# A two-table gather in a mixture-of-experts layer: the first table's gathers before all of the second's, and rows with a zero coefficient left out

### What is the reference?

```python
def peer_ffn(xn, w_query, sub_keys_1, sub_keys_2, expert_u, expert_v):
    ...
    v1, i1 = lax.top_k(s1, PEER_TOPK)
    v2, i2 = lax.top_k(s2, PEER_TOPK)
    ...
    sc, ci = lax.top_k(cand, PEER_TOPK)
    ...
    gate = jax.nn.softmax(sc.astype(jnp.float32), axis=-1).astype(xn.dtype)
    ...
    def block(args):
        xb, ib, gb = args
        u = jnp.take(expert_u, ib, axis=0)
        act = jax.nn.gelu(jnp.einsum('td,thkd->thk', xb, u), approximate=False)
        vv = jnp.take(expert_v, ib, axis=0)
        return jnp.einsum('thk,thkd->td', gb * act, vv)
    ...

x = x + mix
xn2 = rmsnorm(x, norm_ffn_g[layer])
x = x + peer_ffn(xn2, ...)
return rmsnorm(x, norm_final_g)
```

### What does the change do?

All 32 gathers of `expert_u` are issued first, then all 32 of `expert_v`; `choose(1)` moves ahead of the dots of group 0. The second table is gathered with indices of its own, `v_idx`: the expert's index, plus 16,384 where the coefficient is exactly 0.0. The gather has a bound of 16,383 and skips rows whose index is past it, so that the slot's partition keeps what it held, and TensorE multiplies that by zero. The products of `dot` go to the two halves of `xnT`, which is no longer read by then, and no longer over the gathered row.

```diff
--- before.py
+++ after.py
@@ -133,7 +133,9 @@
         total = after_window(2)
 
         spread = after_window(2 * TOPK * OWN).rearrange("p (g k t) -> p g k t", g=2, t=OWN)
-        idx = sb("idx", [P, 2, TOPK], U32)
+        idx, v_idx = sb("idx", [P, 2, TOPK], U32), sb("v_idx", [P, 2, TOPK], U32)
+        unused = after_window(TOPK)
+        products = [xnT[:, i * UC:(i + 1) * UC, :].rearrange("p k t -> p (k t)") for i in range(2)]
 
         ps = ctx.enter_context(nc.psum_tensor("ps", [P, 8, 512], F32))
         flat = ps[:, :, :].rearrange("p b n -> p (b n)")
@@ -169,9 +171,9 @@
         x1_ready, squared, sum_done, root_done, xn2_ready, xn2_turned, xn2T_ready, rep_done = (
             sem("x1_ready"), sem("squared"), sem("sum_done"), sem("root_done"),
             sem("xn2_ready"), sem("xn2_turned"), sem("xn2T_ready"), sem("rep_done"))
-        s_done, s_copied, soft_in, soft_out, idx_ready, acts_ready, spread_ready = (
+        s_done, s_copied, soft_in, soft_out, idx_ready, acts_ready, v_idx_ready, spread_ready = (
             sem("s_done"), sem("s_copied"), sem("soft_in"), sem("soft_out"), sem("idx_ready"), sem("acts_ready"),
-            sem("spread_ready"))
+            sem("v_idx_ready"), sem("spread_ready"))
         out_ready = sem("out_ready")
 
 
@@ -187,10 +189,10 @@
 
 
         def u_tile(g, k):
-            return WEIGHT_TILES + 2 * TOPK * g + k
+            return WEIGHT_TILES + TOPK * g + k
 
         def v_tile(g, k):
-            return u_tile(g, k) + TOPK
+            return u_tile(g, k) + 2 * TOPK
 
         def last_of(name):
 
@@ -204,11 +206,11 @@
             if before < WEIGHT_TILES:
                 eng.wait_ge(tile_used, before + 1)
                 return
-            g, k = divmod(before - WEIGHT_TILES, 2 * TOPK)
-            if k < TOPK:
-                eng.wait_ge(dotted, g * TOPK + k + 1)
+            m = before - WEIGHT_TILES
+            if m < 2 * TOPK:
+                eng.wait_ge(dotted, m + 1)
             else:
-                eng.wait_ge(summed, g * TOPK + k - TOPK + 1)
+                eng.wait_ge(summed, m - 2 * TOPK + 1)
 
         with nc.Block() as block:
 
@@ -240,16 +242,24 @@
                                           src.unsqueeze(3).broadcast_to([P, C, NH, OWN])).then_inc(gate_w_ready, 1)
 
                 for g in range(2):
-                    for table, tile in ((expert_u, u_tile), (expert_v, v_tile)):
-                        for k in range(TOPK):
-                            if tile is u_tile and k % HALF == 0:
-                                pool.wait_ge(idx_ready, 2 * g + k // HALF + 1)
-                            n = tile(g, k)
-                            free_slot(pool, n)
-                            pool.indirect_dma_start(
-                                ring[:, slot(n), :], None, table,
-                                bass.IndirectOffsetOnAxis(ap=idx[:, g, k:k + 1], axis=0))\
-                                .then_inc(gathered[slot(n)], 16)
+                    for k in range(TOPK):
+                        if k % HALF == 0:
+                            pool.wait_ge(idx_ready, 2 * g + k // HALF + 1)
+                        n = u_tile(g, k)
+                        free_slot(pool, n)
+                        pool.indirect_dma_start(
+                            ring[:, slot(n), :], None, expert_u,
+                            bass.IndirectOffsetOnAxis(ap=idx[:, g, k:k + 1], axis=0))\
+                            .then_inc(gathered[slot(n)], 16)
+                for g in range(2):
+                    pool.wait_ge(v_idx_ready, g + 1)
+                    for k in range(TOPK):
+                        n = v_tile(g, k)
+                        free_slot(pool, n)
+                        pool.indirect_dma_start(
+                            ring[:, slot(n), :], None, expert_v,
+                            bass.IndirectOffsetOnAxis(ap=v_idx[:, g, k:k + 1], axis=0),
+                            bounds_check=NK * NK - 1, oob_is_err=False).then_inc(gathered[slot(n)], 16)
 
             @block.tensor
             def _(pe):
@@ -521,13 +531,9 @@
                     act.wait_ge(s_done, g + 1)
                     nc.scalar.activation(scores[:, :, :].rearrange("p s n -> p (s n)"), ps[:, 7 - g, 0:2 * NK], ACT.Copy)\
                         .then_inc(s_copied, 1)
-                    if g == 0:
-                        act.wait_ge(soft_in, 1)
-                        nc.scalar.activation(gate[:, 0, :], gate[:, 0, :], ACT.Exp).then_inc(soft_out, 1)
+                    act.wait_ge(soft_in, g + 1)
+                    nc.scalar.activation(gate[:, g, :], gate[:, g, :], ACT.Exp).then_inc(soft_out, 1)
                 for g in range(2):
-                    if g:
-                        act.wait_ge(soft_in, 2)
-                        nc.scalar.activation(gate[:, 1, :], gate[:, 1, :], ACT.Exp).then_inc(soft_out, 1)
                     act.wait_ge(dotted, TOPK * (g + 1))
                     nc.scalar.activation(acts[:, g, :], dots[:, g, :], ACT.Gelu).then_inc(acts_ready, 1)
                 nc.scalar.activation(WARM, WARM, ACT.Sqrt)
@@ -744,15 +750,21 @@
 
                 def dot(g, k):
                     n = u_tile(g, k)
+                    done = TOPK * g + k
+                    if done >= 2:
+                        dve.wait_ge(dotted, done - 1)
                     wait_landed(dve, n)
                     u = ring[:, slot(n), :]
-                    nc.vector.scalar_tensor_tensor(out=u, in0=u, scalar=1.0, in1=x_rep, op0=ALU.mult, op1=ALU.mult,
+                    nc.vector.scalar_tensor_tensor(out=products[k % 2], in0=u, scalar=1.0, in1=x_rep, op0=ALU.mult, op1=ALU.mult,
                                                    accum_out=dots[:, g, k:k + 1]).then_inc(dotted, 1)
 
                 def weigh(g):
 
                     dve.wait_ge(acts_ready, g + 1)
                     chain(nc.vector.tensor_tensor(acts[:, g, :], acts[:, g, :], gate[:, g, :], ALU.mult))
+
+                    chain(nc.vector.tensor_scalar(unused, acts[:, g, :], 0.0, float(NK * NK), ALU.is_equal, ALU.mult))
+                    nc.vector.tensor_tensor(v_idx[:, g, :], unused, idx[:, g, :], ALU.add).then_inc(v_idx_ready, 1)
                     nc.vector.tensor_tensor(spread[:, g, :, :], acts[:, g, :].unsqueeze(2).broadcast_to([P, TOPK, OWN]),
                                             same_token[:, 0:OWN].unsqueeze(1).broadcast_to([P, TOPK, OWN]), ALU.mult)\
                         .then_inc(spread_ready, 1)
@@ -760,14 +772,12 @@
                 query_turned(0)
                 choose(0)
                 query_turned(1)
+                choose(1)
                 dve.wait_ge(rep_done, 1)
-                for k in range(TOPK):
-                    dot(0, k)
-                weigh(0)
-                choose(1)
-                for k in range(TOPK):
-                    dot(1, k)
-                weigh(1)
+                for g in range(2):
+                    for k in range(TOPK):
+                        dot(g, k)
+                    weigh(g)
 
 
                 dve.wait_ge(squared, 2)
```

### Where does the old version spend its time?

One profiled execution on the slowest core, in us unless ns is written; L12 is line 12 of the kernel. 1 busy time (PEld: TensorE's weight loads), 2 busy tenths in 40 slices (PEclk: granted clock), 3 DMA queues, 4 the chain that ended last, 5 costly groups with the idle time before them and its releaser, 6 DMA issues.

```text
span 492.7 us, 4266 instructions; the slowest of 8 cores (489.5 to 492.7 us)
## 1 busy us (share of the span) xinstructions
PE 264.3 (54%) x1606; PEld 96.8 (20%) x1606; DVE 126.9 (26%) x241; ACT 35.3 (7%) x60; POOL 64.7 (13%) x73
## 2 busy tenths in 40 slices
PE   0599889878855566666566633001556400005664
PEld 0385263216521221000123211000000000000000
DVE  0324111001210000000201608877600177760001
ACT  2412100000010002000000000001100000020000
POOL 2100000000000000000000373332332233330000
PEclk9999788888855555555575555555755555556556
DMA  7999999999999999999999999999999999999991
GB/s 215 329 344 345 345 346 347 327 332 338 344 343 348 340 339 331 337 351 341 349 343 345 332 330 341 346 344 345 339 342 325 343 334 346 340 345 339 340 327 47
DMA packets 22491, 162.34 MB, mean 329 GB/s; under 512 B 2500, under 2 KB 2500, under 8 KB 2760
## 3 DMA queue, kind: packets, MB, share of 16 engines
q1 hardware_dynamic: 13104, 94.64, 56.3%
q0 software_dynamic: 9216, 67.11, 39.8%
q10 hardware_dynamic: 152, 0.32, 0.3%
HBM read 161.80 MB, written 0.26 MB: 329 GB/s over the span
## 4 chain that ended last, share of the span: by engine, by line
DMA 53%; SPq 33%; PE 7%; issue 2%; DVE 1%; POOL 1%; ACT 1%; DVEq 0%; POOLq 0%; ACTq 0%
SPq L222 33%; DMA ring<-expert_v,idx 19%; DMA ring<-expert_u,idx 18%; DMA ring<-weights 14%; PE ps L301 3%; DMA x_nat<-x_window 2%; PE ps L268 2%; PE ps L291 1%; POOL ring L249 1%; DVE ring L749 1%; PE ps L436 1%; ACT x_nat L458 0%; PE ps L281 0%; PE ps L308 0%; SPq L205 0%
## 5 line engine op out<-in xcount | busy, mean ns | idle before, releaser
L436 PE MATMUL ps<-ring,x_nat 128*32 128x512 f32 x256 | 57.3, 989 | 128.3 <-DVE x_nat L756 94.3
L268 PE MATMUL ps<-ring,xnT 128*32 128x256 f32 (+1 forms) x512 | 73.5, 587 | 25.8 <-DMA ring<-weights 25.8
L749 DVE SCALAR_TENSOR_TENSOR ring<-ring,ps 128x2048 f32<-128x2048 f32 x32 | 72.7, 2287 | 51.2 <-DMA ring<-expert_u,idx 51.2
L249 POOL DMA_INDIRECT ring<-expert_u,idx x32 | 30.1, 941 | 304.0 <-PE ps L268 264.9
L436 PEld LDWEIGHTS ps<-ring,x_nat 128*32 128x32 f32 x256 | 7.6, 137 | 178.7 <-issue 178.7
L394 PE MATMUL ps<-ring,mixT 128*32 128x512 f32 x128 | 30.9, 1057 | 17.8 <-DMA ring<-weights 17.0
L268 PEld LDWEIGHTS ps<-ring,xnT 128*32 128x32 f32 (+1 forms) x512 | 25.4, 145 | 73.5 <-issue 70.4
L249 POOL DMA_INDIRECT ring<-expert_v,idx x32 | 29.9, 934 | 63.4 <-DVE ring L749 63.4
L268 PE MATMUL ps<-ring,work 128*32 128x256 f32 x256 | 27.1, 574 | 18.8 <-DMA ring<-weights 18.8
L268 PEld LDWEIGHTS ps<-ring,work 128*32 128x32 f32 x256 | 10.3, 150 | 35.6 <-issue 34.8
L301 PE MATMUL ps<-xnT,work 128*128 128x256 f32 x64 | 14.0, 379 | 0.0
(11 more groups left out here) (161 smaller groups left out, 165.0 us busy)
## 6 DMA issues: line engine op xcount, KB each, us to landing
ring<-weights SPq DMA_DIRECT2D x88, 1024.0 KB, 33.8
x_nat<-x_window SPq DMA_DIRECT2D x2, 1024.0 KB, 10.2
ring<-expert_u,idx POOLq DMA_INDIRECT x32, 40.4
ring<-expert_v,idx POOLq DMA_INDIRECT x32, 46.1
smalls<-small ACTq DMA_DIRECT2D x1, 297.5 KB, 8.9
out<-work SPq DMA_DIRECT2D x1, 256.0 KB, 2.0
sxT<-gains ACTq DMA_DIRECT2D x1, 18.0 KB
```

The lines of the kernel that those rows point to most:

```text
L249: pool.indirect_dma_start(ring[:, slot(n), :], None, table, bass.IndirectOffsetOnAxis(ap=idx[:, g, k:k + 1], axis=0))\
L268: last = nc.tensor.matmul(ps[g * rows_of:(g + 1) * rows_of, bank, 0:width], lhs(k, g), w[:, kk * 1024 + g * width:kk * 1024 + (g + 1) * wi ...
L436: last = nc.tensor.matmul(ps[b * OWN:(b + 1) * OWN, 4, :], spread[:, g, k, :], v[:, b * BLOCK:(b + 1) * BLOCK], start=False, stop=g == 1 a ...
L749: nc.vector.scalar_tensor_tensor(out=u, in0=u, scalar=1.0, in1=x_rep, op0=ALU.mult, op1=ALU.mult, accum_out=dots[:, g, k:k + 1]).then_inc( ...
```

### How fast was the old version?

| what | value |
|---|---|
| time, median of 3 runs | 498.17 us (496.79 to 498.32) |
| profiled execution, span of the slowest core | 492.7 us |
| spans of the 8 cores in it | 489.5 to 492.7 us |
| PE busy | 264.3 us (54%) |
| DVE busy | 126.9 us (26%) |
| POOL busy | 64.7 us (13%) |
| ACT busy | 35.3 us (7%) |
| choosing the experts of group 1 on DVE | from 343.1 to 357.7 us |
| first `dot` of group 0 on DVE | starts at 298.2 us |
| DMA traffic | 162.34 MB, mean 329 GB/s |
| of it by the gathers' queue | 67.11 MB, 39.8% of 16 engines' span |
| gathers, issue to landing, median | expert_u 40.4 us, expert_v 46.1 us |

### What was predicted before the run?

The prediction took transfers to bound the kernel where the change acts. A quarter of the second table's 98 us, less a tenth for uneven loads, gave 98 x 0.22 = 21 us off: 498.2 - 21 = 477 us, range 464 to 495.

### Did it help?

The kernel now needs 4.4% less time.

The changed kernel takes 475.56 us (median of 4 runs, 474.82 to 475.95); the kernel before took 497.69 us in the runs beside it (4 runs). The ratio is 0.956, with a 95% interval of 0.9544 to 0.9578: 22 us, or 4.4%, faster. The profiled execution took 475.66 us, and its slowest core has a span of 473.8 us. The spans of the two profiled executions differ by less than the runs, 492.7 - 473.8 = 18.9 us, because the one of before is 4 to 6 us shorter than its runs and this one less than 2.

A forecast was written before the change was run, and what follows sets the result against it.

The forecast's parts named there:

- The stretch is bound by transfers: Gathers where the change acts: DMA share 0.99, waits almost only for gathers, 3.07 us a tile, 98 us for the second table.
- The new order is worth nothing by itself: Gathers and dots: issuing in the new order alone gains nothing, since sixteen gathers in flight keep the queue full until about 341 us.
- the prediction's unfavourable case: GELU gives tiny numbers, not zeros; nothing is left out, later dots and extra index work cost: 501 us; slower given 0.10.
- the later start: Dots on DVE: choosing group 1 (14.6 us) now precedes them, so the first starts near 315 instead of 298 us.
- DVE did catch up: Dots on DVE after the later start: a dot takes 2.29 us against 3.07 us for a tile, so DVE catches up.
- How many coefficients are exactly zero: Second table's rows: if GELU is exactly zero below a value between -13 and -5, a seventh to a third go; a quarter taken.
- A tenth of it lost to uneven loads of the DMA engines: Second table's gathers: about a tenth of the quarter's saving lost to uneven loads of 16 engines, leaving 98 x 0.22 = 21 us.
- TensorE stays below the transfers: Second table's tiles: TensorE's 57.3 us for 32 tiles stays under the 77 us of gathers left.
- The last seven microseconds stay: End of the kernel: the seven microseconds behind the last gather stay as before.

### Why was the prediction right?

The prediction said 477 us with a range of 464 to 495, and 475.56 us was measured. The main cause of the outcome is that a quarter of the second table's rows is no longer fetched, in a stretch that is bound by transfers from end to end. With the same kernel fetching every row the time is 497.26 us against 497.01 before; with exactly 25% of the rows left out evenly it is 472.27 us; and leaving out the rows with a zero coefficient, 24.1% of them and scattered as they fall, gives 475.56.

- **The stretch is bound by transfers**, 3.07 us for a tile of 1 MB: right. A quarter of the second table's 32 tiles at that price is 24.6 us, and leaving out every fourth partition's rows saved 24.7.
- **The new order is worth nothing by itself**: right, as long as every row is fetched: ratio 1.001 (0.9997 to 1.0024). The few microseconds of cost that the prediction's unfavourable case (no coefficient exactly zero, 501 us) set for the later start did not come either (497.26 us). The first dot was said to start near 315 us and started at 315.5. DVE did catch up, but late: on the slowest core it waits for a gather again only at about 386 us, near the end of the first table. The sixteen gathers in flight covered all of that, with the DMA share at 0.99 to 1.00 from 310 to 390 us.
- **How many coefficients are exactly zero**: a seventh to a third was said, a quarter taken; 23.3% to 25.5% by core were measured, 24.1% in the mean. This carried the size of the forecast, and it was partly luck: the range of -13 to -5 for the value below which ScalarE's GELU is exactly zero rests on nothing in the profile of before. By an estimate, 24.1% of a normal distribution with a deviation of 12 lie below about -8.4; no run measured that value.
- **A tenth of it lost to uneven loads of the DMA engines**: the size is about right, though no row stood behind it. Priced at what an evenly spread row saves, the 24.1% are worth 23.7 us, and 21.8 us came: 8% are lost. That uneven loads cost time is shown, in the extreme: a quarter of the rows taken from partitions 0 to 31 alone saved 12 us and not 24.7. That the 2 us here are lost in this way is seen in the traces: from 440 us to the last landing the engines are idle for 5.2 us in the changed kernel and 3.3 us in the one that leaves out every fourth partition's rows (mean of the eight cores). How uneven the load of each engine was is not on record. The two terms of this sum also erred in opposite directions, a quarter taken for 24.1% and a tenth for 8%.
- **TensorE stays below the transfers**: right. Its 32 tiles took 50.4 us of busy time instead of 57.3, and it waited 114.9 us for gathers in all. On the slowest core the granted clock went from 0.57 (390 to 410 us) to 0.74 (430 to 450 us), between the two levels of 1.2 GHz (0.50) and 2.4 GHz, while the tiles came at shorter intervals.
- **The last seven microseconds stay**: missed on the slowest core, where 11.5 us passed from the last landing to the end instead of 7.0. TensorE spent 5.56 us on three tiles behind the last landing (granted clock 0.66 at 460 to 470 us), where the kernel before spent 1.10 on one. On the other seven cores it is 1.10 to 1.90, and the end comes 7.0 to 8.0 us behind the last landing. The slowest core had one of the earliest last landings, 462.32 us; with the seven microseconds it would have ended at about 469.3, and the next core ended at 472.8, so the miss cost the profiled execution about 1 us. Why three tiles were left to the end there is open.
- **What the prediction did not say** is what the order is for. It called the order worth nothing, which is true only with every row fetched. With the rows left out but the old order kept, the time is 498.27 us, ratio 1.0029 to before: the indices then wait for the coefficients of their own group, the DMA queue runs dry twice, and all of the gain is given back. The saving needs both halves, the rows left out and something else to fetch meanwhile.

### What carries over to other kernels?

In a stretch bound by transfers, a row that isn't fetched saves its full share of the transfer time, and an index past the table's bound is a way not to fetch it. But the decision comes at the end of a chain (last row, dot, GELU, index), so there must be other gathers to keep the queue full until then; without them a saving of 22 us became a loss of 1. What is left out should be spread over the partitions: the same number of rows from 32 neighbouring partitions saved only half as much (12 us and not 24.7, in one run).

### What did the runs show of the hardware that was not expected?

- A row past the bound is still a packet. The count of packets is 22,491 before and 22,492 after, with 953 more under 512 bytes. In the trace's records of single packets those take 9 ns, against some 383 ns in the mean for a packet of 8 KB, so a row left out costs its engine next to nothing. The issue of a bounded gather with its new indices keeps GpSimd busy for 985 ns instead of 934.
- The profile page's total of HBM reads does not follow what is skipped: it reads 161.80 MB before and after, while the DMA line falls from 162.34 to 154.54 MB. The DMA line is the one to trust here, since the time follows it.
- One DMA engine moves 26.1 GB/s when half of them are idle (209 GB/s at a share of 0.50, with the rows of partitions 0 to 31 left out) and 20.6 to 21.7 when all are busy (326 to 347 GB/s, in the changed kernel). So the sixteen share a limit, and it isn't their own speed that bounds the kernel. On all eight cores half of the engines were idle at the same time, so no run shows whether the limit belongs to one core or to several. The Trainium skill, page DMA: Bandwidth & Descriptors, section Bandwidth, puts the HBM side's share for one core at about 358 GB/s and the fabric's limit at 435. By an estimate from that page the fabric's limit is 435 / 16 = 27.2 GB/s for an engine; the measured 26.1 is just below it, and the 326 to 347 GB/s of all sixteen are below the 358.
